# First stage of a hybrid decoder block: norm weights broadcast on TensorE, and a new order of tiles and GLU groups

### Which function is being tuned?

```python
def rms_norm(x, g):
    y = xf * lax.rsqrt(jnp.mean(xf * xf, axis=-1, keepdims=True) + RMS_EPS)
    return (y * g.astype(jnp.float32)).astype(x.dtype)
...
    h = rms_norm(x, g_pre_mix[l])
    z = h @ w_in[l]
    q, k, v, glu_in, z_ga, z_gc = jnp.split(z, ...)
...
    h = glu_in + b_glu
    u, gate = jnp.split(h, 2, axis=-1)
    u = u * jax.nn.sigmoid(gate)          # GLU, then causal depthwise conv, width 31
...
    x = x + rms_norm(merged @ w_mix_out[l], g_post_mix[l])
    x = x + rms_norm(swiglu_ffn(rms_norm(x, g_pre_ffn[l]), ...), g_post_ffn[l])
```

### Which lines change?

Three things change in the first stage.

1. The norm weights for all partitions, `gbc1` (128 x 1,024), came by a DMA of 512 KB. Now a DMA brings one row of 4 KB (`grow`), two fp32 matmuls with a vector of ones (`gone`) spread it over 128 partitions in PSUM, and VectorE copies it to `gbc1`.
2. GLU weights for c = 0, 1, 2 are asked for after the powers of tiles 0, 1 and 5, where it was 1, 3 and 5; and the loads of tiles 4 and 5 wait until the square of tile 1 is done.
3. The order of the work is now tiles 0 to 3, the groups (0, 0) and (1, 0), tiles 4 to 7, and then groups with two tiles behind each; it was tiles 0 to 5, then groups with two tiles behind each. The squares of tiles 4 to 7 stand behind the gate of group (1, 0) on ScalarE, and the scalings of tiles 4 and 5 behind its GLU product on VectorE.

Several counters of one engine also share one semaphore (`SHARE`), which makes room for the new ones.

```diff
+SHARE = {"ms": "pow", "rs": "pow", "ms5": "pow", "rs5": "pow", "msn": "pow", "rsn": "pow", "ms6": "pow", "rs6": "pow",
+         "lt1": "lt", "lt2": "lt", "lz": "lt", "le": "lsig", "ll": "lsig", "id0": "ident",
+         "m2": "lnstat", "var": "lnstat", "nm": "lnstat", "lnv": "rstd", "ms6h": "pow", "sq6h": "sq6", "f2h": "f2"}
...
     def inc(self, name, *key):
-        return self.number(name, key, name, 1)
+        return self.number(name, key, SHARE.get(name, name), 1)
...
     def own_order(self):
-        out = [("t", n) for n in range(6)]
-        n = 6
-        for tt in range(4):
+        out = [("t", n) for n in range(4)] + [("g", 0, 0), ("g", 1, 0)] + [("t", n) for n in range(4, 8)]
+        n = 8
+        for tt in range(1, 4):
             for c in (0, 1):
                 out.append(("g", c, tt))
                 for k in range(2):
...
         self.pA_load(e, 0)
-        e.dma_start(out=self.gbc1[:, :], in_=self.gbc_d[:, 3, :]).then_inc(*tk.dma("gbc1", 0))
-        for n in range(1, 6):
+        e.dma_start(out=self.grow[:, :], in_=self.gbc_d[0:1, 3, :]).then_inc(*tk.dma("gbc1", 0))
+        for n in range(1, 4):
             self.pA_load(e, n)
...
+        e.wait_ge(*tk.at("sq", 1))
+        for n in range(4, 6):
+            self.pA_load(e, n)
         for n in range(6, 22):
             self.pA_load(e, n)
...
         for n in range(19):
             power(n)
-            if n in (1, 3, 5):
-                load_wg(n // 2)
+            if n in (0, 1, 5):
+                load_wg(min(n, 2))
...
+        e.wait_ge(*tk.at("gone"))
+        e.wait_ge(*tk.at("gbc1"))
+        for half in range(2):
+            ins = e.matmul(self.bank[half][:, :], self.gone[:, :], self.grow[:, half * 512:(half + 1) * 512],
+                           start=True, stop=True)
+        ins.then_inc(*tk.inc("gps"))
...
         for step in self.own_order():          # ScalarE
             if step[0] == "t":
-                square(step[1] + 4)
+                if step[1] >= 4:
+                    square(step[1] + 4)
                 evac(step[1])
             else:
                 gate(step[1], step[2])
+                if step == ("g", 1, 0):
+                    for n in range(4, 8):
+                        square(n)
...
+        e.wait_ge(*tk.at("gps"))
+        e.tensor_copy(out=self.gbc1[:, :], in_=self.pst[0][:, :]).then_inc(*tk.number("gbs", (), "vset", 1))
         scale(0)
         scale(1)
         for step in self.own_order():          # VectorE
             if step[0] == "t":
-                scale(step[1] + 2)
+                if step[1] not in (2, 3):
+                    scale(step[1] + 2)
                 evac(step[1])
             else:
                 glu(step[1], step[2])
+                if step == ("g", 1, 0):
+                    scale(4)
+                    scale(5)
```

More of the change, by code:

```diff
@@ L355, in pA_tiles @@
         self.gbc1 = A.alloc("gbc1", [128, 1024], F32)
+        self.grow = over(self.nc, "grow", [1, 1024], F32, self.o_wq)
+        self.gone = over(self.nc, "gone", [1, 128], F32, self.o_wq + 4096)
         self.wtap = [A.alloc("wtap%d" % i, [128, NPH * NM * NPH], F32) for i in range(2)]
@@ L540, in glu @@
                 e.wait_ge(*tk.at("u", *self.slots[n - 2]))
+            if n == 0:
+                e.wait_ge(*tk.at("gbs"))
             k = 16 if tt < 0 else 4 * tt + 3
@@ L716, in scale @@
             if n == 0:
-                e.wait_ge(*tk.at("gbc1"))
+                e.wait_ge(*tk.at("gbs"))
             if n >= 4:
@@ L759, in pA_vector @@
         e.memset(self.nhalf[:, :], -0.5).then_inc(*tk.number("nhalf", (), "vset", 1))
+        e.memset(self.gone[:, :], 1.0).then_inc(*tk.number("gone", (), "vset", 1))
         e.memset(self.one[:, :], 1.0).then_inc(*tk.number("one", (), "vset", 1))
```

### What did one profiled run look like?

The page is one execution under the profiler, slowest core; times in us unless marked ns, Lnnn a source line. Parts: engine busy times, 40 slices in busy tenths (PEclk is TensorE's granted clock), DMA queues, the critical chain, the costliest instruction groups (busy, mean ns, idle before and its releaser), DMA issues.

```text
span 1457.9 us, 26236 instructions; the slowest of 8 cores (1450.9 to 1457.9 us)
## 1 busy us (share of the span) xinstructions
PE 1344.8 (92%) x9152; PEld 723.1 (50%) x9152; DVE 688.2 (47%) x970; ACT 559.5 (38%) x1081; POOL 390.6 (27%) x490
## 2 busy tenths in 40 slices
PE   2978998999999999999599999889999999999997
PEld 1444554665665755765244444344444444444443
DVE  3768991365566566467444444663121333121122
ACT  3634332366676576575411111442111232111111
POOL 3749972144154165140000000322110110000000
PEclk9999999999999999999699999999999999999999
DMA  9485633122324215113915010905864212444111
GB/s 239 148 208 169 133 114 86 23 63 63 60 56 87 64 38 116 23 59 91 241 36 87 16 29 2 259 1 99 154 109 81 64 44 68 78 72 75 27 58 58
DMA packets 50832, 127.52 MB, mean 87 GB/s; under 512 B 7168, under 2 KB 24592, under 8 KB 50320
## 3 DMA queue, kind: packets, MB, share of 16 engines
q0 software_dynamic: 15456, 56.14, 22.6%
q1 hardware_dynamic: 33808, 64.45, 14.4%
q10 hardware_dynamic: 1440, 5.24, 1.1%
HBM read 155.06 MB, written 22.63 MB: 122 GB/s over the span
## 4 chain that ended last, share of the span: by engine, by line
PE 73%; issue 3%; DMA 3%; ACT 2%; DVE 2%; POOL 0%; DVEq 0%; SPq 0%; ACTq 0%; POOLq 0%
PE ps L332 58%; PE ps L1566 10%; DMA sT<-sn_d 3%; PE ps L1045 2%; PE ps L1023 2%; DVE tmp L1214 1%; ACT P L1115 1%; PE ps L1472 0%; ACT lnd L1133 0%; DVE t L1431 0%; DVE xs L1464 0%; DVE acc L1181 0%; ACT junk L1416 0%; ACT rb L1138 0%; ACT qT L1085 0%
## 5 line engine op out<-in xcount | busy, mean ns | idle before, releaser
L332 PE MATMUL ps<-h2T,wf 128*128 128x512 bf16 x1408 | 304.2, 379 | 1.9 <-ACT h2T L1479 1.9
L332 PEld LDWEIGHTS ps<-h2T,wf 128*128 128x128 bf16 x1408 | 137.7, 98 | 167.9 <-issue 2.0
L332 PE MATMUL ps<-hT_own,wq 128*128 128x512 bf16 x768 | 184.0, 389 | 7.2 <-PEq L278 4.0
L1605 DVE TENSOR_TENSOR aT<-sgf,ps 128x512 bf16<-128x512 f32 x88 | 60.5, 687 | 236.4 <-PE ps L332 236.4
L1566 PE MATMUL ps<-wf,aT 128*128 128x512 bf16 x704 | 153.4, 379 | 0.0
L1214 DVE SCALAR_TENSOR_TENSOR tmp<-ps,bias 128x256 f32<-128x256 f32 (+3 forms) x296 | 134.4, 494 | 40.3 <-PE ps L1023 29.4
L1579 ACT ACTIVATE sgf<-ps 128x512 f32<-128x512 f32 x88 | 52.5, 597 | 246.6 <-PE ps L332 246.6
L1115 ACT ACTIVATE P<-tmp 128x256 bf16<-128x256 f32 (+2 forms) x256 | 107.2, 465 | 82.5 <-DVE tmp L1214 79.4
L332 PE MATMUL ps<-hT_own,wglu 128*128 128x512 bf16 (+1 forms) x640 | 121.0, 343 | 3.1 <-DVE uT L740 3.1
L332 PE MATMUL ps<-hT_own,wgt 128*128 128x512 bf16 x512 | 118.1, 385 | 0.0
L332 PEld LDWEIGHTS ps<-hT_own,wq 128*128 128x128 bf16 x768 | 70.4, 99 | 95.1 <-issue 21.5
(11 more groups left out here) (132 smaller groups left out, 1789.5 us busy)
## 6 DMA issues: line engine op xcount, KB each, us to landing
wf<-w_f POOLq DMA_DIRECT2D x55, 512.0 KB, 5.6
wq<-w_qkv POOLq DMA_DIRECT2D x12, 768.0 KB, 9.4
xin<-x_own SPq DMA_DIRECT2D x16, 512.0 KB, 12.9
x<-x_own SPq DMA_DIRECT2D x16, 512.0 KB, 23.0
y<-x SPq DMA_DIRECT2D x16, 512.0 KB, 2.6
bias<-bias SPq DMA_DIRECT2D x12, 512.0 KB, 8.7
xin<-x_halo ACTq DMA_DIRECT2D x10, 512.0 KB, 5.7
u_d<-uT SPq DMA_DIRECT2D x8, 520.0 KB, 6.9
```

What stands on the lines that cost most here:

```text
L332: ins = e.matmul(out, l, r, start=(start and i == 0), stop=(stop and i == len(pairs) - 1))
L1605: e.tensor_tensor(out=self.aT[:, j, qq * 512:(qq + 1) * 512], in0=self.sgf[n % 2][:, :], in1=self.bank[self.p6_pair(n) + 1][:, :], op=ALU. ...
```

### How fast was the old version?

| what | before |
|---|---|
| time, median of 3 | 1461.02 us |
| profiled execution: span of the slowest core | 1457.9 us |
| TensorE (PE) busy | 1344.8 us, 92% |
| VectorE (DVE) busy | 688.2 us, 47% |
| ScalarE (ACT) busy | 559.5 us, 38% |
| GpSimd (POOL) busy | 390.6 us, 27% |
| chain that ended last: PE | 73% |
| spans of the eight cores | 1450.9 to 1457.9 us |

### Faster or slower?

The edit cost 1.2% of the run time.

The change made the kernel slower: 1477.6 us (1477.4 to 1478.7, four runs), 1.0123 times the kernel before, with a 95% interval of 1.0107 to 1.0140. At 1461 us that is 18 us.

What follows compares the result with a forecast made beforehand. TensorE, busy 92% of the span, was taken as the bound, passing first-stage changes to the end nearly unchanged. A gain of 2.7 minus 1.2, about 1.5 us off 1461, gave 1459.5 us, between 1454.5 and 1463.5.

Steps and rivals of the forecast that it cites:

- What bounds the kernel: Whole kernel: TensorE, busy 92% of the span; what the first stage wins or loses arrives at the end nearly unchanged.
- The first pair near 19 us, the second group done near 29: First stage: earlier weights and only four tiles needed let the first GLU group start near 19 us, from 28.58.
- About 4 us idle behind it: Behind the second GLU group: TensorE idles about 4 us for gate, square, power and scaling.
- The third group at 41 us: After ScalarE's seven squares and two evacuations, about 11 us, the third GLU group starts at 41 us against 43.66.
- the gain of 2.7 us: At the third GLU group's start: the gain entered in the net sum, from 41 us against 43.66.
- Two transposes, estimated at 1.2 us, are still owed: At the third GLU group: eight tiles transposed instead of ten, so two transposes remain, costing 1.2 us.
- The way to the other side: First stage: lower clock, third and fourth groups at 5.10 instead of 3.62 us, late tiles 10, 11; 3 us later, 1464.
- What was counted as gain: First stage: 0.52 MB less transferred, 2.1 us at 254 GB/s; GLU weights asked for near 9 instead of 13.69 us.

### Why was the prediction wrong?

The prediction was 1459.5 us, 1.5 us faster than before, in a range of 1454.5 to 1463.5. The time was 1477.6 us, 1.0123 times before, outside the range and on the other side, though within the 2% to which it gave 0.98.

**The main cause of the outcome.** The new order takes away the distance between a tile and the group that needs it. A GLU group of 512 tokens needs four tiles. Before, two further tiles and a group stood between the last of these and that group; now that last tile stands directly in front of it. TensorE then waits for a chain that has nothing to cover it, 3.83 us twice, and the clock falls in each wait. The new order alone, put into the kernel before, took 1.0152 times the time of before; the rest of the change without it took 0.9995. With two more tiles put ahead of the third group, which restores the distance, the ratio fell from 1.0123 to 1.0045. The end of the mixed part, in which own tiles and GLU groups alternate, taken at the start of the second GLU group of c = 2, fell from 90.5 to 80.4 us, against 74.1 before.

**What bounds the kernel: right.** It said that what the first stage wins or loses arrives at the end nearly unchanged. In five kernels the change in the time followed the shift of the mixed part's end within 1.7 us.

**The first pair near 19 us, the second group done near 29: right.** They came at 19.15 and 29.05 us. Weights were asked for at 7.60 us, where near 9 was said, and the first scaling moved from 10.19 to 10.85.

**About 4 us idle behind it: right.** It was 4.63 us.

**The third group at 41 us: 2.7 us too early.** It came at 43.70. The row of tiles ahead of it was priced by ScalarE alone, seven squares and two evacuations at about 11 us. By the rows, 1.05 and 1.01 us each, that sum is 9.4 us. On top of the 29 us and the 4 us idle, 11 us would give 44; the 41 only comes out if the idle time lies inside ScalarE's row. It did: ScalarE did this work from 29.73 to 40.18 us, 10.45 us with a wait of 1.16 for tile 10. But ScalarE was not the limit. VectorE's and GpSimd's part was left out:

```profile
38.57 1.29 DVE L743 SCALAR_TENSOR_TENSOR xsp<-xin,stat,gbc 128x1024 bf16<-128x1024 f32 x1 [1.00 <-POOL stat L458]
...
40.37 2.47 DVE L743 SCALAR_TENSOR_TENSOR xsp<-xin,stat,gbc 128x1024 bf16<-128x1024 f32 x2
42.76 0.69 DVE L751 COPY hT_own<-ps 128x1024 bf16<-128x1024 bf16 x1
```

The scalings of tiles 4 to 7 each waited 0.60 to 1.07 us for GpSimd's 1/rms. By the profile GpSimd was busy 8.43 of the 10.02 us from 33.68 to 43.70, the fifth of the busy times here (PE, PEld, DVE, ACT, POOL):

```profile
33.68:43.70 10.02, 4.05 (x33) 3.10 (x34) 7.45 (x7) 5.45 (x11) 8.43 (x12) 0.50 0.87 191
```

Tile 7 was so transposed only at 40.60 to 41.61 us, and VectorE copied it out at 42.76, behind the scalings of tiles 8 and 9, another 1.15 us. No run separates the two. The gain was read too large as well: 43.66 us is the third group of the core that was latest there, and the median of the cores before was 41.4. By medians the third group came 1.8 us later than before, so the gain of 2.7 us was not there at all.

**"Two transposes, estimated at 1.2 us, are still owed": this step failed.** It saw that ten tiles had been transposed at the third group before and eight after, and counted the two missing ones as TensorE work to be done later. As work they were priced well, about 0.8 us in the trace. But they were a lead. Without them the chain from transposition to copy stands open ahead of each later pair of groups: tile 11 was transposed at 55.66 us, and VectorE, which takes its instructions in order, did a GLU product and two scalings first and copied it at 58.56. From the third group to the first halo tile for c = 2 the stretch grew by 14.85 us, not by 1.2: 7.18 us idle and 7.67 us busy. That ScalarE and VectorE execute strictly in order is also what the Trainium skill says (page "TensorE: Matmul & The Clock Gate", section "Architectural detail: the array is 16× 32×32, not 1× 128×128"); here the trace agrees, with a copy that was ready 2.9 us before it ran.

**The way to the other side: right in kind, far too small.** It named the lower clock, groups of 5.10 instead of 3.62 us, and put that with late tiles at 3 us and 1464 us in all. Tiles 10 and 11 did come late, their squares waited 1.16 and 3.42 us for the loads, but they did not hold up the groups that need them: the transposes of both ran before the 3.83 us wait. The clock did fall, to 0.50, and the first group of each later pair took 6.12, 5.07 and 6.22 us. With matmuls of no use in TensorE's idle time these ran at 4.38, 3.61 and 3.61 us, and the mixed part ended 4.9 us earlier, so about 5 us of the 16.4 hang on the clock. For the second and third of these groups it fell in the two waits that the missing distance made. For the first it was at 0.50 since the row of tiles behind the first pair, and that group still took 5.32 us with the distance restored. The Trainium skill says of TensorE's clock (page "TensorE: Matmul & The Clock Gate", section "What's actually happening") that its default state is throttled and that activity releases it; the granted clock of 0.50 behind an idle stretch of 3.83 us, and of 1.00 behind one of 1.70 us, agrees.

**What was counted as gain.** The 0.52 MB less to transfer and the earlier weights were real but gained nothing in the old order: there the mixed part ended at 73.8 us with them and the held-back loads, and at 74.1 without. In the new order these parts together were worth 4.2 us.

**What stays open.** Of the 18.0 us, 16.4 lie ahead of the end of the mixed part. The other 1.6 us were not followed further. The 6.3 us that stay with the distance restored were read from the traces (4.63 us of idle time ahead of tile 4, a third group that starts 3.2 us later and takes 5.32 us) but not taken apart by a run. No run gave GpSimd less to do in the row of tiles. No run moved VectorE's copy ahead of its scalings, so how much of each 3.83 us wait that alone would remove is not known.

### What carries over to other kernels?

In an order that several engines share, look at every consumer and count what stands between it and the last piece that it needs; a change that brings the first consumer forward by starting with fewer pieces takes that distance from all later ones, unless the order gives it back. Price a lost lead as the open chain (here 3.83 us), times the number of consumers that then wait for it (here two), and not as the work of the missing pieces (1.2 us by the estimate). Where TensorE idles for some microseconds again and again, add what its clock then costs, here 4.9 us beside 7.2 us of idle time. Read a start time on every core before counting a gain from it: here one core showed 43.66 us where the median was 41.4.

### What did the runs show of the hardware that was not expected?

- Useless matmuls paid. 34 of them in idle time lowered the ratio from 1.0123 to 1.0084. The two intervals overlap a little, but the mixed part ends at 84.5 to 86.1 us on the eight cores, against 89.6 to 91.2 without them. The granted clock stayed at 1.00 for the useful matmuls behind the waits of groups (0, 2) and (0, 3), where it was 0.50 without.
- At the start of the program the granted clock's column doesn't fit the durations. Between 0 and 20 us it says 1.00 in before and after, but eight transposes take 1.01 us there (at 17.09 us in after), as they do at 0.50 later, and 0.61 us where the clock is 1.00 (at 54.00 us). The 32 matmuls of the first pair took 9.90 us, 309 ns each, under a granted clock of 1.00, where 16 took 3.62 us, 226 ns each, later on. So the level there is read from durations and not from the column, the third from the end:

```profile
0.00:20.00 20.00, 8.64 (x39) 4.58 (x40) 9.58 (x22) 8.13 (x12) 7.33 (x16) 1.00 0.87 193
```

- Two fp32 matmuls of 512 columns, with one row of weights, show in the trace as four and took 3.75 us. They lie wholly ahead of the first tile's transposition, which starts at 12.28 us with them (core 7) and at 11.62 before (core 3). With them in the old order the kernel took 0.9995 times before, so nothing of that shows in the time.
